# Projection work in quarters between the attention units

## What was changed

- Each fill group behind a pass is cut into quarters, and these are spread over all units of the pass (`parts`). In step 1 the keys' groups stand earlier.
- TensorE issues the value products of a unit one unit later, behind the scores of the unit after the next.
- There are four places PT for exponentials and four ring places for weights, in place of three and five.
- The two diagonal units of a pass pair key tiles 0 with 3 and 1 with 2 (`pair`), so that each has 640 columns, in place of 896 and 384.
- VectorE joins a head's halves by one product into a new buffer `half1` and one addition over all 512 columns, in place of a product for the factors and four additions of 128 columns that read PSUM.
- ScalarE and VectorE empty the fill groups' banks at the changed positions, and GpSimd starts the loads one pass earlier.

```diff
...
 NEG = -30000.0
-NRING = 5
+NRING = 4
+NPT = 4
 NSQ = 6
...
     if t == 1:
-        rest = [("k", 0), ("v", 0), ("o", 4), ("k", 1), ("v", 1), ("o", 5), ("k", 2), ("v", 2), ("o", 6), ("k", 3), ("v", 3), ("o", 7)]
-        out = [[("o", 2)], [("o", 3)]] + [rest[2 * n:2 * n + 2] for n in range(6)]
-        for j in range(4, 8):
-            out += [[("k", j)], [("v", j)]]
+        out = [[("o", 2)], [("o", 3)]] + [[] for p in range(14)]
+        rest = [("k", 0), ("v", 0), ("k", 1), ("o", 4), ("k", 2), ("v", 1), ("k", 3), ("o", 5), ("k", 4), ("v", 2),
+                ("k", 5), ("o", 6), ("k", 6), ("v", 3), ("k", 7), ("o", 7), ("v", 4), ("v", 5), ("v", 6), ("v", 7)]
+        for n, el in enumerate(rest):
+            out[2 + n * 14 // len(rest)].append(el)
     elif t == 2:
...
         return [[] for p in range(16)]
-    for j in range(7):
-        out[[p for p in range(16) if ("k", j) in out[p]][0] + 3].append(("l", j))
+    for j in range(8):
+        at = [p for p in range(16) if ("k", j) in out[p]][0] + 3
+        if at < 16:
+            out[at].append(("l", j))
     return out
...
 FILL = [([("o", 0), ("o", 1)] if t in (1, 2) else []) + sum(SLOTS[t], []) for t in range(4)]
+def parts(t, p, kp):
+    n = 2 * t + 2
+    all_of = [(FILL[t].index(el), part) for el in SLOTS[t][p] for part in range(1 if el[0] == "l" else 4)]
+    return all_of[-(-kp * len(all_of) // n):-(-(kp + 1) * len(all_of) // n)]
 SLOT = [{el: p for p in range(16) for el in SLOTS[t][p]} for t in range(4)]
...
+def pair(t, kp):
+    if kp < 2 * t:
+        return [(2 * kp, 0, 0), (2 * kp + 1, 0, 512)]
+    if kp == 2 * t:
+        return [(4 * t, 0, 0), (4 * t + 3, 384, 128)]
+    return [(4 * t + 1, 128, 0), (4 * t + 2, 256, 256)]
 def mask_after(t):
...
-                def out_proj(T, j, b=None):
+                def out_proj(T, j, b=None, parts=range(8)):
                     if j == 0:
...
                     r = PLACE[("o",) + T + (j // 2,)]
-                    if j % 2 == 0:
+                    if j % 2 == 0 and 0 in parts:
                         weights(("o",) + T + (j // 2,))
...
                         pe.wait_ge(xatt.sem, xatt.at(T, j - 2))
-                    for hh in range(8):
+                    for hh in parts:
                         m = pe.matmul(bank(6 + j % 2 if b is None else b), lhsT=ring[r % NRING][:, hh, 128 * (j % 2):128 * (j % 2) + 128], rhs=oT(T[1])[:, hh, :, :],
                                       start=hh == 0, stop=hh == 7)
-                    m.then_inc(wo_mm.sem, wo_mm.one(T, j))
+                    if 7 in parts:
+                        m.then_inc(wo_mm.sem, wo_mm.one(T, j))
...
-                def fill(s, t, f):
+                def fill(s, t, f, part):
...
                     after, b = (s, t + 1), 6 + f % 2
-                    if f >= 2:
+                    two = range(2 * part, 2 * part + 2)
+                    if f >= 2 and part == 0:
                         emptied(s, t, f - 2)
                     if kind == "o":
-                        out_proj((s, t - 1), n, b)
+                        out_proj((s, t - 1), n, b, two)
                     elif kind == "l":
...
                     elif kind == "k":
-                        if n == 0:
+                        if n == 0 and part == 0:
                             pe.wait_ge(hnorm.sem, hnorm.at(("a", s, t + 1), 7))
                         r = PLACE[("k",) + after + (n // 2,)]
-                        if n % 2 == 0:
+                        if n % 2 == 0 and part == 0:
                             weights(("k",) + after + (n // 2,))
-                        for kc in range(8):
+                        for kc in two:
                             i = pe.matmul(bank(b), lhsT=ring[r % NRING][:, kc, 128 * (n % 2):128 * (n % 2) + 128], rhs=H[1][:, kc, :],
                                           start=kc == 0, stop=kc == 7)
-                        i.then_inc(proj_mm.sem, proj_mm.one(after, n))
+                        if part == 3:
+                            i.then_inc(proj_mm.sem, proj_mm.one(after, n))
                     else:
                         r = PLACE[("v",) + after + (n // 2,)]
-                        if n % 2 == 0:
+                        if n % 2 == 0 and part == 0:
                             weights(("v",) + after + (n // 2,))
-                        for h in range(2):
-                            q = 2 * (n % 2) + h
-                            for kc in range(8):
-                                i = pe.matmul(bank(b, 256 * h, 256 * h + 256), lhsT=H[1][:, kc, 128 * q:128 * q + 128], rhs=ring[r % NRING][:, kc, :],
-                                              start=kc == 0, stop=kc == 7)
+                        h = part // 2
+                        q = 2 * (n % 2) + h
+                        for kc in range(4 * (part % 2), 4 * (part % 2) + 4):
+                            i = pe.matmul(bank(b, 256 * h, 256 * h + 256), lhsT=H[1][:, kc, 128 * q:128 * q + 128], rhs=ring[r % NRING][:, kc, :],
+                                          start=kc == 0, stop=kc == 7)
+                        if part % 2:
                             i.then_inc(vmm.sem, vmm.one(after, 2 * n + h))
...
                         head, c = p // 2, p % 2
-                        i = 2 * kp - 4 * t
-                        lo = 128 * i if i >= 0 else 0
-                        for e in range(2):
-                            kt = 2 * kp + e
-                            if e == 0 or i < 0:
-                                out, first = bank(b + e, lo), lo
-                            else:
-                                out, first = bank(b + 1, 0, 384 - lo), lo + 128
-                            m = pe.matmul(out, lhsT=KT[:, head, 128 * kt:128 * kt + 128], rhs=QZ[c][:, head, first:512],
+                        i = kp - 2 * t
+                        for kt, first, at in pair(t, kp):
+                            m = pe.matmul(PS[:, 512 * b + at + first:512 * b + at + 512], lhsT=KT[:, head, 128 * kt:128 * kt + 128], rhs=QZ[c][:, head, first:512],
                                           start=True, stop=i < 0 or mask_after(t))
                         if i >= 0 and not mask_after(t):
-                            for out in (bank(b, lo, lo + 128), bank(b + 1, 0, 128)):
+                            for out in (bank(b, 128 * i, 128 * i + 128), bank(b + 1, 0, 128)):
                                 m = pe.matmul(out, lhsT=ident, rhs=negmask, start=False, stop=True)
...
                         head, c = p // 2, p % 2
-                        i = 2 * kp - 4 * t
+                        i = kp - 2 * t
                         bo = 4 + 2 * (p % 2) if t == 3 else 4
...
                                 pe.wait_ge(vcp_v.sem, vcp_v.at(T, 15))
-                        for e in range(2):
-                            kt = 2 * kp + e
-                            early = 128 * (kt - 4 * t) if e and i >= 0 else 0
-                            for q in range(max(0, kt - 4 * t), 4):
-                                at = 512 * e + 128 * q - early
+                        for kt, first, at in pair(t, kp):
+                            for q in range(first // 128, 4):
                                 m = pe.matmul(bank(bo + q // 2, 129 * (q % 2), 129 * (q % 2) + 129),
-                                              lhsT=PT[v % 3][:, at:at + 128], rhs=Vb[:, kt, head, 0:129],
-                                              start=kt == 0 and q % 2 == 0, stop=kt == 4 * t + q, skip_group_check=True)
+                                              lhsT=PT[v % NPT][:, at + 128 * q:at + 128 * q + 128], rhs=Vb[:, kt, head, 0:129],
+                                              start=kt == 0 and q % 2 == 0, stop=kt == 4 * t + min(q, 2), skip_group_check=True)
                         m.then_inc(pv_mm.sem, pv_mm.one(T, p, kp))
...
                     scores(1)
-                    f = 0
                     if late(t):
                         out_proj((s, t - 1), 1, 7)
-                        f = 2
-                    v = 0
+                    v, last_values = 0, None
                     for U in range(len(units)):
...
                             scores(U + 2)
+                        if last_values is not None:
+                            values(last_values, v)
+                            v += 1
+                            last_values = None
                         if units[U][0] == "s":
-                            values(U, v)
-                            v += 1
-                            if units[U][2] == last:
-                                for _ in SLOTS[t][units[U][1]]:
-                                    fill(s, t, f)
-                                    f += 1
+                            for f, part in parts(t, *units[U][1:]):
+                                fill(s, t, f, part)
+                            last_values = U
+                    values(last_values, v)
...
                                 proj_cp2.sem, proj_cp2.one(T, m))
```

(61 more changed lines are left out.)

## What the kernel has to compute

```python
def diff_attention(h, wq, lam, subln_g, wo, k, v, lam_init):
    q = (h @ wq).reshape(B, S, 2, N_HEADS, HEAD_DIM)
    ...
        s = jnp.einsum('bqchd,bkchd->bchqk', qi, k).astype(jnp.float32) * sm_scale
        ...
        s = jnp.where(mask, s, jnp.finfo(jnp.float32).min)
        p = jax.nn.softmax(s, axis=-1)
        attn = p[:, 0] - lam_full * p[:, 1]
        return jnp.einsum('bhqk,bkhe->bqhe', attn.astype(v.dtype), v)
    ...
    o = rmsnorm(o, subln_g) * (1.0 - lam_init)
    return o.reshape(B, S, V_WIDTH) @ wo
```

## The kernel as it stood

| | before |
|---|---|
| median of 3 runs | 3231.9 us (3231.89 to 3233.23) |
| the profiled execution | 3232.07 us |
| its span, slowest core | 3230.5 us |
| TensorE busy | 3014.8 us, 93% |
| VectorE busy | 1963.0 us, 61% |
| ScalarE busy | 1637.3 us, 51% |
| GpSimd busy | 1160.2 us, 36% |
| chain that ended last | TensorE 71%, VectorE 11%, ScalarE 7%, issue 6%, GpSimd 2% |

### Its profile

How to read it: one execution, slowest core, us unless ns; L and a number is a source line. 1 busy time by engine, 2 the same in 40 slices (tenths; PEclk the granted TensorE clock), 3 DMA queues, 4 the chain that set the end, 5 groups by cost and what they waited for, 6 DMA issues and landing times.

```text
span 3230.5 us, 51638 instructions; the slowest of 8 cores (3223.3 to 3230.5 us)
## 1 busy us (share of the span) xinstructions
PE 3014.8 (93%) x17728; PEld 1529.7 (47%) x17728; DVE 1963.0 (61%) x2729; ACT 1637.3 (51%) x2117; POOL 1160.2 (36%) x1157
## 2 busy tenths in 40 slices
PE   3999999989889899999999999999899989999997
PEld 0444444556555544444344444446555555444443
DVE  6796783665442357469757858737563424663971
ACT  3452441456766955355346325414567488352542
POOL 7363340332132234146526524314223232340631
PEclk9999999999999999999999999999999999999998
DMA  6444353643323045455437434454442500553634
GB/s 143 72 79 73 59 91 59 105 73 56 64 40 60 2 73 92 69 119 107 82 76 154 74 67 78 82 87 81 73 73 34 85 2 14 93 91 59 124 60 97
DMA packets 72747, 244.17 MB, mean 76 GB/s; under 512 B 8080, under 2 KB 8720, under 8 KB 72496
## 3 DMA queue, kind: packets, MB, share of 16 engines
q0 software_dynamic: 53776, 206.95, 38.3%
q1 hardware_dynamic: 17568, 31.81, 3.3%
q10 hardware_dynamic: 1152, 2.10, 0.2%
HBM read 430.85 MB, written 16.78 MB: 139 GB/s over the span
## 4 chain that ended last, share of the span: by engine, by line
PE 71%; DVE 11%; ACT 7%; issue 6%; POOL 2%; DMA 1%; DVEq 0%; ACTq 0%; SPq 0%; POOLq 0%
PE PS L495 31%; PE PS L540 17%; DVE arena L1093 7%; PE PS L724 5%; ACT arena L1016 5%; PE PS L755 5%; PE PS L467 3%; PE PS L608 3%; PE PS L645 2%; PE PS L680 2%; PE PS L397 1%; PE PS L690 1%; POOL arena L1676 1%; DVE xTs L1093 1%; ACT arena L903 1%
## 5 line engine op out<-in xcount | busy, mean ns | idle before, releaser
L495 PE MATMUL PS<-H,ring 128*128 128x512 bf16 x5632 | 1229.8, 380 | 28.3 <-DVE arena L1093 25.7
L1093 DVE SCALAR_TENSOR_TENSOR arena<-PS,vecs,arena 128x1023 f32<-128x1023 f32 x704 | 890.8, 1278 | 201.5 <-ACT uh L906 121.6
L495 PEld LDWEIGHTS PS<-H,ring 128*128 128x128 bf16 x5632 | 549.3, 98 | 700.4 <-issue 48.4
L903 ACT ACTIVATE arena<-PS,vecs 128x1024 f32<-128x1024 f32 x352 | 423.3, 1203 | 526.8 <-PE PS L495 525.6
L1016 ACT ACTIVATE arena<-PS,kq 128x1024 bf16<-128x1024 f32 (+2 forms) x640 | 591.9, 985 | 150.7 <-PE PS L724 79.6
L1618 POOL TENSOR_TENSOR arena<-arena 128x1024 bf16<-128x1024 f32 x176 | 416.3, 2365 | 596.9 <-ACT arena L889 596.3
L540 PE MATMUL PS<-arena 128*128 128x512 bf16 x2816 | 622.2, 379 | 6.2 <-DMA arena<-wdn 3.8
L540 PEld LDWEIGHTS PS<-arena 128*128 128x128 bf16 x2816 | 275.2, 98 | 339.8 <-issue 9.8
L755 PE MATMUL PS<-arena 128*128 128x129 bf16 x4352 | 353.4, 221 | 28.8 <-POOL arena L1676 17.4
L724 PE MATMUL PS<-arena 128*128 128x512 bf16 (+3 forms) x1280 | 340.3, 348 | 38.1 <-ACT arena L1016 25.2
L755 PEld LDWEIGHTS PS<-arena 128*128 128x128 bf16 x4352 | 286.6, 98 | 151.8 <-issue 75.5
(11 more groups left out here) (122 smaller groups left out, 2527.1 us busy)
## 6 DMA issues: line engine op xcount, KB each, us to landing
ring<-wup POOLq DMA_DIRECT2D x176, 512.0 KB, 5.4
arena<-wdn POOLq DMA_DIRECT2D x64, 704.0 KB, 6.5
xTs<-xT SPq DMA_DIRECT2D x64, 256.0 KB, 8.9
ring<-wk POOLq DMA_DIRECT2D x32, 512.0 KB, 5.4
ring<-wq POOLq DMA_DIRECT2D x32, 512.0 KB, 5.4
ring<-wv POOLq DMA_DIRECT2D x32, 512.0 KB, 6.4
ring<-wo POOLq DMA_DIRECT2D x32, 512.0 KB, 5.8
outT<-xTs SPq DMA_DIRECT2D x56, 256.0 KB, 4.1
```

The costliest lines, as they stand in the source:

```text
L495: m = pe.matmul(bank(2 * p + half), lhsT=w[:, kc, 128 * part:128 * part + 128], rhs=H[half][:, kc, :], start=kc == 0, stop=kc == 7)
L903: act.activation(out=y, in_=PS[:, 1024 * p:1024 * p + 1024], func=AF.Identity, bias=vcol(C_CB + l * 44 + ch), scale=vcol(C_CW + (l * 3 + 2 ...
L1093: return dve.scalar_tensor_tensor(out=out, in0=in0, scalar=scalar, in1=in1, op0=op0, op1=op1)
```

## On the chip

About level: a run takes 0.43% less time than it did.

The changed kernel took 3219.5 us (median), beside 3232.2 us for the kernel before: a ratio of 0.9957 with a 95% interval of 0.9943 to 0.9970. It is 12.7 us faster by these medians and some 14 us by the ratio, and the interval lies clear of 1. The median of the changed kernel counts two of six executions in which one die ran at a lower clock, and every ratio here leaves such executions out.

What follows compares the result with a forecast made beforehand. No one engine was taken as full throughout attention; TensorE was longer with fill groups, nearly even with ScalarE in the last step. Returned waits of 29 to 31 us less 4 for the ring left 26: 3,232 to 3,206 us, between 3,183 and 3,228.

Steps and rivals of the forecast that it cites:

- Balanced exponentials: Attention's diagonal units: 640 and 640 columns hold the same 1,280 as 896 and 384, so they add nothing.
- ScalarE's idle time, 43.0 and 28.9 us: Last attention step: idle before ScalarE's two wide forms, of which TensorE's own work allows only 3.35 us in 25.
- The wait for GpSimd's mask: Attention: value products wait 8.9 us a sequence for the mask; issuing them one unit later should remove it nearly whole.
- The quarters: Attention before the last step: quarter groups should remove most of the scores' wait for an exponential, 12.8 us a sequence in all.
- A little over half of 51 us of waits: TensorE's attention waits, 25.5 us a sequence, 51 us for both: some 29 to 31 us should come back.
- The ring: One ring place less: weights may come late after attention steps, an estimated 1 us at each of four places.
- everything else was to stay the same: Outside the removed waits and the ring's cost, everything, matmul columns included, was to be unchanged.

## Review

### Why the prediction was right in its direction, and where it failed

The main cause of the gain is the balanced diagonal pair: the last two exponentials of each pass have 640 columns each, in place of 896 and 384. With the pair alone put into the kernel before, it took 0.9967 (0.9942 to 0.9993) of its time, beside 0.9957 (0.9943 to 0.9970) for the whole change. The two intervals overlap, so it is not shown that the rest, quarters and later values above all, gains anything on the slowest core.

A sequence is worked in four steps, 0 to 3, each with a projection and 16 attention passes, and groups of projection products fill gaps of TensorE in all but the last. A pass is made of units: scores, their exponential, and the value products with it. The change cut the groups into quarters spread over the units, issued the value products one unit later, took one of five ring places for weights, and evened out the diagonal pair.

ScalarE sets the pace of the attention in the last step, and in each pass it sat idle for 0.42 us behind the exponential of 384 columns. That is 0.59 us of work. The next scores also take 0.59 us, but they start 0.26 us later, when the exponential of 896 columns has given its banks free. Two exponentials of 640 columns take 0.79 us each. The idle time ahead of the wide exponentials of that step fell from 7.8 to 2.4 us, and the step from 140.4 to 135.8 us with the pair alone, to 135.1 us with everything.

The prediction had 3,206 us as its likeliest time, 26 us faster, with a range up to 3,228; 3,219.5 us lies in that range, but the gain is half of the forecast one, and most of it comes from a part that was forecast to give nothing. That the time fell in the range is in part luck. Its steps in turn:

- Balanced exponentials were to add nothing. This step failed. The sum of columns and of busy time is indeed the same (25.5 us a step in both forms), but the wait is set by the shortest member. The prediction read ScalarE's idle time, 43.0 and 28.9 us, for the last step, yet these are sums over all steps: in the last step ScalarE was idle 7.8 us ahead of its wide exponentials, and that was what could be had there. By step lengths the pair alone gives 6.6 us of attention in each sequence (431.0 to 424.4 us).
- The wait for GpSimd's mask was to go nearly whole with the later values. It fell from 8.9 to 1.1 us. Yet it bought nearly nothing in the last step, which follows ScalarE and not TensorE. With the pair alone the wait for the mask was still 4.2 us there, on core 5, and the step took 135.8 us; with the whole change that took this wait away, it took 135.1 us.
- The quarters were to remove most of the wait for exponentials ahead of the last step. This step failed on four of the five cores read. On cores 0, 3, 5 and 7 that wait was 6.3 us up to the last step, in five gaps, and is 5.1 us now, in five gaps; core 4 went from 13.3 to 5.1 us, its short gaps being named differently. In the whole attention it stood at 12.7 to 12.8 us before and at 13.7 to 14.1 after on those four. The reordering shows in the length of the attention of step 2: 124.2 us before, 123.2 with the pair alone, 116.0 with everything, and 123.3 with everything but the quarters. The quarters go only with the values one unit later, since the change also lets VectorE empty a pass's banks before it closes the pass; how much of the 7 us belongs to each of the three was not separated. Without the quarters the kernel took 1.0155 of the time before, without the later values 1.0204.
- A little over half of 51 us of waits was to come back. The attention steps gave 13.4 us in each sequence, 27 us in both, close to the 29 to 31 us of the sum. Half of it is the pair's, so the size was right for the wrong reason: the rest of the change gave 6.8 us a sequence.
- The ring was to cost 4 us, at four places behind attention steps. The size was about right and the place was not: with four places in place of five alone the kernel took 1.0017 (1.0004 to 1.0029), some 5 us more, and that lay in the projection of step 0. In the changed kernel 46.1 us became 47.2 there in the median and 50.0 to 50.4 on three of the cores.
- One cost was missing: everything else was to stay the same. The projections grew by 5.0 us in the median sequence, 10 us in both. The projections of steps 1 and 2 grew from 23.0 and 23.1 to 25.0 and 24.7 us; the ring of four alone left both as they were. In step 1 about half of the loss is the order in which VectorE ends a step: with the last products ahead of the last quarters it stayed at 25.3 us, and with the last pass closed first as well it fell to 24.1. In step 2 the earlier products gave 0.5 us and that order nothing. What makes the rest was not isolated; a likely part, only argued, is that a whole value group no longer stands behind the last products and covers VectorE's closing work.

The attention of step 1 gained nothing in all this: 105.5 us before, 104.3 with the pairs alone, 106.2 in the changed kernel. Its trace shows a wait for VectorE that was not there. VectorE scales eight chunks of the next input, its two inputs both in SBUF, while GpSimd squares chunks of the same tensor. Here is core 4 of the changed kernel, first GpSimd's and VectorE's timeline, then, of the scaling line in 711.6 to 712.6 and in 716 to 718.9 us, the minimum, median and maximum of an operation in ns:

```profile
712.00 2.04 POOL L1680 TENSOR_TENSOR sqs<-xTs 128x512 bf16<-128x512 f32 x2
715.92 3.01 POOL L1680 TENSOR_TENSOR sqs<-xTs 128x512 bf16<-128x512 f32 x2 [1.88 <-PE PS L746]
```

```profile
711.62 9.18 DVE L1110 SCALAR_TENSOR_TENSOR H<-xTs,vec,rstd 128x512 bf16<-128x512 f32 x8
```

```profile
L1110 DVE SCALAR_TENSOR_TENSOR H<-xTs,vec,rstd x1: 2977/2977/2977, 711.6 to 711.6; 128x512 bf16<-128x512 f32 x1
...
L1110 DVE SCALAR_TENSOR_TENSOR H<-xTs,vec,rstd x3: 737/1521/1522, 715.8 to 718.0; 128x512 bf16<-128x512 f32 x3
```

In the kernel before, core 4, the squares ended at 700.88 us and the next began at 708.42; the scaling lay between, at 747 to 749 ns an operation, 5.38 us in all. Now it takes 9.18 us. The first half of a head stands behind it on VectorE, so TensorE waits 3.20 us for that, its longest wait in the step, and after it runs at a lower clock: the granted clock was 0.83 from 719 to 729 us. GpSimd came late because in its own order a ring load stood ahead of the squares, and that load waited 5.25 us for TensorE. On core 3 the clock fell earlier in the step, behind a wait of 1.94 us for an exponential. There TensorE waited only 1.54 us for VectorE, and the step took 104.7 us in place of 106.3 to 106.6 on the others in that sequence. That is read from the traces; it was not tried alone.

The Trainium skill bears on this in GPSIMD Engine Reference, section Specifications: GpSimd's way to SBUF is shared with VectorE, with contention when a VectorE instruction has two SBUF inputs. The trace agrees: 2,977 and 1,521 ns beside the squares, 737 ns without.

The slowest core is worse off than the median, 11 us in place of 17. Some single short waits are followed by a stretch at the lower clock, and which core meets how many differs. The mean granted clock was 0.990 on core 7 before, the slowest there, and 0.987 on core 4 of the changed kernel. One minus that, times the span, is an estimate of 32 and 42 us at which clock was missing. Core 3 of the changed kernel, the fastest, had 0.990, and with the pair alone every core had 0.990 to 0.992: so the clock fell more often with the rest of the change than with the pair alone. That fits the slowest core gaining nothing beyond the pair; it was not tried by itself.

### What to carry to other kernels

- Where two engines run nearly even, look at the shortest instruction of the pace-setting one: it must be as long as what the other does meanwhile. An equal sum of columns says nothing of that, and evening out two sizes may be worth more than a reordering.
- A list of waits is a poor measure of a gain. Cut both traces at the same events and compare the lengths of the steps; changes that are made together must be undone one at a time and also tried alone, since here undoing either of two made the kernel slower than before the change, and one small part alone gave most of the gain.
- When an in-order engine is given new work ahead of what others wait for, look at the last iteration of each step and at what slides beside it on the engine with which it shares memory.

### What the runs showed of the hardware

- After a wait of TensorE of 2 to 3 us its clock fell in some cases, and then the wait cost more than its length. On core 4 of the changed kernel it waited 2.14 us for a key weight, and the next matmuls of 512 columns, eight at a time, took 2.33 and 2.97 us in place of 1.89, at a granted clock of 0.83 over 10 us from 582.6; step 0's projection took 50.0 us, 3.2 us more than the 46.8 us on core 5, which waited for no weight there:

```profile
585.19 2.33 PE L631 MATMUL PS<-H,ring 128*128 128x512 bf16 x8 [2.14 <-DMA ring<-wk]
587.31 0.63 PE L685 MATMUL PS<-arena,csts 128*128 128x512 bf16 x1
587.74 2.97 PE L631 MATMUL PS<-H,ring 128*128 128x512 bf16 x8
590.54 0.38 PE L685 MATMUL PS<-arena,csts 128*128 128x512 bf16 x1
590.76 1.89 PE L631 MATMUL PS<-H,ring 128*128 128x512 bf16 x8
```

  A matmul of 0.38 us became one of 0.63 us and then was 0.38 us again: the engine went to the lower of its two levels (1.2 and 2.4 GHz) after the wait and came back. The Trainium skill, in TensorE: Matmul & The Clock Gate, section Part 1: The HAM clock gate, has these two levels and says that activity decides between them; the rows above agree.

  The clock does not fall after every such wait. In step 1 of the first sequence of the kernel before, all eight cores waited 2.81 us for an exponential. On cores 1, 4 and 7 the granted clock then fell, and the attention of that step took 106.2 to 106.4 us; on the other five it stayed at 1.00, and the step took 105.0 us. The rows, with the length, the busy time of TensorE, its weight loads, VectorE, ScalarE and GpSimd, the granted clock, and the DMA share and GB/s, are core 4 from 697 to 710 us, and core 5 over the whole step:

```profile
697.00:710.00 13.00, 9.97 (x63) 6.01 (x63) 9.90 (x17) 6.56 (x10) 4.21 (x5) 0.87 0.30 43
```

```profile
702.30:807.30 105.00, 96.50 (x872) 64.82 (x871) 56.25 (x128) 64.36 (x80) 30.09 (x33) 1.00 0.33 55
```

- Operations of VectorE with two inputs in SBUF took two to four times as long while GpSimd squared a tensor (1,521 and 2,977 ns, 737 ns alone).
- Exponentials of 384, 640, 896 and 1,024 columns took 587, 792, 1,007 and 1,112 ns: about 0.82 ns a column and a fixed part near 270 ns, so that two balanced ones cost what the uneven two cost.
